# Sums of exponentials on ScalarE's accumulator, and 14 unread matmuls behind the sums of squares of six norms

## The diff under test

Every exponential of the attentions also adds its results along the free axis through ScalarE's accumulator, straight into the place where VectorE's sums went, and VectorE's sums and the drains behind them are gone. Six of the norms get 14 matmuls of 128 x 128 weights with 512 columns behind their sums of squares; they multiply the high part of the next weights with itself and write to PSUM bank 0, where nobody reads them, and the next stage overwrites them. They wait for the split of these weights alone. The norms in the first mixer, in the memory attentions and before the experts stay as they were.

```diff
--- before.py
+++ after.py
@@ -198,6 +198,9 @@
 TURNS = SLOTS * PER_SLOT
 PIECES = 6 * TURNS
 RAWS, SPLITS = 4, 4
+
+
+WARM = 14
 
 
 def first_piece(g):
@@ -833,13 +836,17 @@
             pe.drain().then_inc(met, 1)
             pe.wait_ge(met, at.step("projection copied out"))
 
-        def pe_norm(pe, at):
+        def pe_norm(pe, at, warm=0):
 
             for c in range(4):
                 pe.wait_ge(squared, 4 * at.n["norm"] + c + 1)
                 for k in (2 * c, 2 * c + 1):
                     last = mm(ps[:, 4, 0:S], cst("ones"), mix[:, k, :], start=k == 0, stop=k == KT - 1)
             last.then_inc(summed, 1)
+            if warm:
+                pe.wait_ge(lo_ready, at.value("half", scale=2) + 1)
+            for _ in range(warm):
+                mm(ps[:, 0, :], w_hi[:, half_slot(at, 0), 0:P], w_hi[:, half_slot(at, 0), 0:512], start=True, stop=True)
             at.add("norm")
 
         def x_ready(pe, at):
@@ -1702,17 +1709,17 @@
         def tensor_program(pe, at):
             pe_first_mixer(pe, at)
             pe_memory(pe, at, 0)
-            pe_norm(pe, at)
+            pe_norm(pe, at, WARM)
             pe_ff(pe, at)
-            pe_norm(pe, at)
+            pe_norm(pe, at, WARM)
             pe_diff(pe, at)
             pe_memory(pe, at, 1)
             pe_norm(pe, at)
             pe_moe(pe, at)
             for l in range(2):
-                pe_norm(pe, at)
+                pe_norm(pe, at, WARM)
                 pe_second_mixer(pe, at, l)
-                pe_norm(pe, at)
+                pe_norm(pe, at, WARM)
                 pe_ff(pe, at)
 
 
@@ -1909,7 +1916,7 @@
                 act.wait_ge(shifted, n + hd + 1)
                 for u in (2 * hd, 2 * hd + 1):
                     last = activate(ae[:, u, :], banks(4, 4)[:, u * S:(u + 1) * S], ACT.Exp, scale=q_root[:, u:u + 1],
-                                    bias=shift[:, u:u + 1])
+                                    bias=shift[:, u:u + 1], accum_out=tiny[:, 24 + u:25 + u])
                 last.then_inc(raised, 1)
 
             for c in range(ahead, 2):
@@ -2169,7 +2176,8 @@
                 for part in range(2):
                     for u in range(4):
                         o = d_exp[p % 2][part][:, u, :]
-                        last = activate(o, o, ACT.Exp, bias=d_shift[p][:, 4 * part + u:4 * part + u + 1])
+                        last = activate(o, o, ACT.Exp, bias=d_shift[p][:, 4 * part + u:4 * part + u + 1],
+                                        accum_out=d_total[p][:, 4 * part + u:4 * part + u + 1])
                 last.then_inc(d_raised, 1)
 
             def weigh_second(p):
@@ -2297,7 +2305,7 @@
                 act.wait_ge(pair_shifted, 8 * l + 4 * qb + pair + 1)
                 for u in (2 * pair, 2 * pair + 1):
                     last = activate(exps[qb][:, u, :], banks(4, 4)[:, u * S:(u + 1) * S], ACT.Exp, scale=64 ** -0.5,
-                                    bias=q_shift[qb][:, u:u + 1])
+                                    bias=q_shift[qb][:, u:u + 1], accum_out=q_total[qb][:, u:u + 1])
                 last.then_inc(pair_raised, 1)
 
             def probabilities(pair):
@@ -2594,8 +2602,6 @@
             def probabilities(hd):
                 us = slice(2 * hd, 2 * hd + 2)
                 dve.wait_ge(raised, n + hd + 1)
-                nc.vector.reduce_sum(total[:, us], ae[:, us, :], AX)
-                dve.drain()
                 nc.vector.reciprocal(total[:, us], total[:, us])
                 dve.drain()
                 nc.vector.tensor_tensor(ae[:, us, :], ae[:, us, :], scalars(total[:, us], [P, 2, S]),
@@ -3121,9 +3127,6 @@
 
             def totals(p):
                 dve.wait_ge(d_raised, p + 1)
-                for part in range(2):
-                    nc.vector.reduce_sum(d_total[p][:, 4 * part:4 * part + 4], d_exp[p % 2][part], AX)
-                dve.drain()
                 nc.vector.reciprocal(d_total[p], d_total[p])
                 dve.drain()
                 second = d_total[p].rearrange("p (u c) -> p u c", c=2)[:, :, 1]
@@ -3242,8 +3245,6 @@
             def total(qb, pair):
                 us = slice(2 * pair, 2 * pair + 2)
                 dve.wait_ge(pair_raised, 8 * l + 4 * qb + pair + 1)
-                nc.vector.reduce_sum(q_total[qb][:, us], exps[qb][:, us, :], AX)
-                dve.drain()
                 last = nc.vector.reciprocal(q_total[qb][:, us], q_total[qb][:, us])
                 if qb == 0:
                     last.then_inc(pair_summed, 1)
```

## The computation

```python
def rms_norm(x, gain):
    xf = x.astype(F32)
    y = xf * lax.rsqrt(jnp.mean(xf * xf, axis=-1, keepdims=True) + NORM_EPS)
    return (y * gain.astype(F32)).astype(x.dtype)
...
        p = jax.nn.softmax(jnp.where(visible, s + bias, NEG_INF), axis=-1)   # differential attention
        attn = p[:, :, 0] - lam * p[:, :, 1]
...
    p = jax.nn.softmax(jnp.einsum('bthd,bmhd->bhtm', q, k) * MEM_HEAD_DIM ** -0.5, axis=-1)   # memory
...
        p = jax.nn.softmax(sc, axis=-1).astype(v.dtype)   # second block
```

## Where the time went without the edit

| what | value |
|---|---|
| time, median of 3 runs | 3035.68 us (3032.42 to 3037.43) |
| profiled execution: own time, span | 3034.3 us, 3032.5 us |
| TensorE (PE) busy | 2797.1 us, 92% |
| VectorE (DVE) busy | 2255.5 us, 74% |
| ScalarE (ACT) busy | 1654.8 us, 55% |
| chain that ended last | PE 61%, DVE 17%, DMA 10%, ACT 5% |
| sums of squares of all norms (L841), median of one | 379 ns, x160 |
| sums of exponentials, memory attentions (L2597), median | 679 ns, x8 |
| sums of exponentials, differential attention (L3125), median | 944 ns, x8 |
| sums of exponentials, second mixers (L3245), median | 677 ns, x16 |

### Profiler output for the unedited kernel

The page is one execution under the profiler, slowest core; times in us unless marked ns, Lnnn a source line. Parts: engine busy times, 40 slices in busy tenths (PEclk is TensorE's granted clock), DMA queues, the critical chain, the costliest instruction groups (busy, mean ns, idle before and its releaser), DMA issues.

```text
span 3032.5 us, 44388 instructions
## 1 busy us (share of the span) xinstructions
PE 2797.1 (92%) x18550; PEld 2492.7 (82%) x18550; DVE 2255.5 (74%) x2582; ACT 1654.8 (55%) x1580; POOL 0.2 (0%) x4
## 2 busy tenths in 40 slices
PE   7646899999899899999999999999999899999999
PEld 6635799998789788888888888888887689988999
DVE  6988445556554688888888888888888667876687
ACT  4201454345554577777677776767776554345443
POOL 0000000000000000000000000000000000000000
PEclk9878899999999899999999999999999999999999
DMA  5100344554243699999999999999999545544453
GB/s 194 53 1 16 110 143 139 185 187 127 85 145 115 234 353 346 349 357 348 358 338 356 355 339 354 339 351 347 351 356 347 201 140 167 181 140 135 149 186 130
DMA packets 238008, 690.46 MB, mean 228 GB/s; under 512 B 10608, under 2 KB 169456, under 8 KB 178416
## 3 DMA queue, kind: packets, MB, share of 16 engines
q1 hardware_dynamic: 235728, 685.52, 63.1%
q10 hardware_dynamic: 2080, 2.10, 0.2%
HBM read 686.53 MB, written 1.05 MB: 227 GB/s over the span
## 4 chain that ended last, share of the span: by engine, by line
PE 61%; DVE 17%; DMA 10%; ACT 5%; DVEq 3%; issue 3%; PEld 0%; PEldq 0%; SPq 0%; ACTq 0%
PE ps L781 18%; PE ps L783 17%; PE ps L782 17%; DMA ring<-moe 10%; DVE w_lo L3341 3%; DVE more_lo L3341 3%; PE ps L841 1%; DVE w_lo L1771 1%; PE ps L1607 1%; DVEq L2460 1%; ACT w_hi L1723 1%; DVE mix L2491 1%; ACT w_hi L1755 1%; ACT arena L1720 1%; DVE act_lo L3382 1%
## 5 line engine op out<-in xcount | busy, mean ns | idle before, releaser
L1771 DVE TENSOR_TENSOR w_lo<-ring,w_hi 128x1024 fp32r<-128x1024 f32 x362 | 437.7, 1223 | 311.3 <-ACT w_hi L1755 306.8
L1755 ACT ACTIVATE w_hi<-ring 128x1024 fp32r<-128x1024 f32 x362 | 380.8, 1057 | 478.9 <-PE ps L783 462.5
L781 PE MATMUL ps<-x_hi,w_hi 128*128 128x256 f32 x1952 | 565.6, 290 | 33.3 <-DVE x_lo L2485 14.2
L782 PE MATMUL ps<-x_lo,w_hi 128*128 128x256 f32 x1952 | 559.5, 287 | 0.0
L783 PE MATMUL ps<-x_hi,w_lo 128*128 128x256 f32 x1952 | 559.2, 286 | 0.0
L3341 DVE TENSOR_TENSOR w_lo<-ring,w_hi 128x2048 fp32r<-128x2048 f32 x232 | 523.4, 2285 | 25.0 <-ACT w_hi L1723 23.7
L1723 ACT ACTIVATE w_hi<-ring 128x2048 fp32r<-128x2048 f32 x232 | 445.2, 1920 | 177.1 <-DMA ring<-moe 167.2
L781 PEld LDWEIGHTS ps<-x_hi,w_hi 128*128 128x128 f32 x1952 | 381.8, 196 | 41.0 <-issue 34.7
L782 PEld LDWEIGHTS ps<-x_lo,w_hi 128*128 128x128 f32 x1952 | 382.2, 196 | 0.4
L783 PEld LDWEIGHTS ps<-x_hi,w_lo 128*128 128x128 f32 x1952 | 381.7, 196 | 0.0
L1723 ACT ACTIVATE more_hi<-ring 128x2048 fp32r<-128x2048 f32 x115 | 220.7, 1919 | 143.6 <-DMA ring<-moe 136.5
(11 more groups left out here) (380 smaller groups left out, 5070.8 us busy)
## 6 DMA issues: line engine op xcount, KB each, us to landing
ring<-moe SPq DMA_DIRECT2D x347, 1024.0 KB, 6.9
more_raw<-moe SPq DMA_DIRECT2D x115, 1024.0 KB, 7.1
ring<-ffn_w_up SPq DMA_DIRECT2D x44, 1024.0 KB, 5.1
ring<-ffn_w_down SPq DMA_DIRECT2D x22, 1024.0 KB, 4.9
ring<-xa_w_kv SPq DMA_DIRECT2D x16, 1024.0 KB, 5.4
ring<-w_in SPq DMA_DIRECT2D x16, 1024.0 KB, 5.9
ring<-da_w_qkv SPq DMA_DIRECT2D x12, 1024.0 KB, 5.2
ring<-ff_w_gate SPq DMA_DIRECT2D x11, 1024.0 KB, 5.4
```

The lines of the kernel that those rows point to most:

```text
L781: mm(o, lhs[0], rhs[0], start=start, stop=False)
L782: mm(o, lhs[0], rhs[1], start=False, stop=False)
L1755: nc.scalar.activation(w_hi[:, half_slot(at, half), :], ring[:, s_, half * 1024:half * 1024 + 1024], ACT.Copy).then_inc(hi_ready, 1)
L1771: nc.vector.tensor_tensor(w_lo[:, i, :], ring[:, s_, half * 1024:half * 1024 + 1024], w_hi[:, i, :], ALU.subtract).then_inc(lo_ready, 1)
```

## On the chip

New time over old: 0.9949, so faster.

| | before | after |
|---|---|---|
| time, median of 4 runs each | 3034.75 us (3032.42 to 3037.43) | 3019.06 us (3016.59 to 3022.94) |
| ratio of after to before, 95% interval | | 0.9949 (0.9934 to 0.9964) |
| profiled execution: own time, span | 3034.3, 3032.5 us | 3022.94, 3021.2 us |
| PE, DVE, ACT busy | 2797.1, 2255.5, 1654.8 us | 2802.7, 2233.7, 1660.2 us |

The kernel became 15.7 us faster, 0.5%. The chain spends 9.6% of the span before and 11.2% after in transfers of the experts' weights, and the code of the experts is the same, so this part of the difference is not put down to the change.

The account below looks back on a forecast made before the run. The prediction took TensorE to pace the kernel where the change acts, its granted clock not always full. It summed -8 + 2.5 - 2 - 3 to about -10.5 us, giving 3025 us, range 3016 to 3032.

Parts of the forecast that it names:

- Sums of exponentials: Attentions: sums leave VectorE, ScalarE's small instructions take back most; 2 us gained in the differential attention, 1.5 us each second mixer.
- Clock behind four norms: Norms before both kinds of feed-forward and the differential attention: unread matmuls hold the clock, giving back some 1.9 us each.
- Fit of the 14 matmuls: Behind a norm's sums of squares: 14 unread matmuls cost about 3.2 us at full rate, just fitting the 3.4 us gap.
- The way to a slower kernel: Unread matmuls at low clock overrun every gap by 2 to 3 us, accumulator costs as much as sums; about 3042 us.
- Charge before the second mixers: Two norms before the second mixers: unread matmuls stand in front of the products, costing 1 to 1.5 us each, 2.5 us.
- Memory attentions: Memory attentions: nothing counted for moving the sums of exponentials off VectorE, since TensorE is busy throughout.

## Looking back

### Why the time fell, and more than the middle of the forecast

**The main cause is the accumulator in the attentions; the unread matmuls are the smaller part.** With the accumulator alone the kernel took 3024.36 us against 3037.9 in the same comparison (ratio 0.9954, 0.9937 to 0.9970), with the unread matmuls alone 3027.84 us (0.9974, 0.9961 to 0.9986); the whole change gave 0.9949 (0.9934 to 0.9964). The intervals of the two parts overlap, and the order of the shares rests on the traces: there the accumulator alone shortened the six stages behind the norms with unread matmuls (three feed-forwards, the differential attention, two second mixers) by 11.8 us and the unread matmuls by 5.1 us; the whole change shortened them by 15.9 us. The range of the forecast, 3025 us (3016 to 3032), held the 3019.06 us, but with nearly equal shares: 5 us from the attentions and 5.5 us net from the norms. That the total lay inside the range is partly luck, as the steps below show.

**Sums of exponentials: right mechanism, too small a size, because ScalarE's price was set too high.** The forecast charged ScalarE with a small instruction for each exponential, said that this takes back most of what the sums cost, and kept 2 us for the differential attention and 1.5 us for each second mixer. By its own figures (four head pairs at 1.22 us and a drain of a like size, 32 exponentials) that is about 0.24 us an exponential. With the accumulator alone these stages fell by 4.5, 3.2 and 3.5 us. The small instruction is there, but most of it lies under its neighbours. ScalarE in the first second mixer, before and then after the change (start us, us, engine, line, what):

```profile
2466.65 3.35 ACT L1720 ACTIVATE arena<-ps,tiny 128x256 f32<-128x256 f32 x8 [0.43 <-DVE tiny L3239]
```

```profile
2466.22 0.47 ACT L1727 ACTIVATE arena<-ps,tiny 128x256 f32<-128x256 f32 x1 [0.43 <-DVE tiny L3242]
2466.59 0.19 ACT L1727 ACTIVATION_READ_ACCUMULATOR arena<-ps,tiny 128x1 f32 x1
2466.68 0.47 ACT L1727 ACTIVATE arena<-ps,tiny 128x256 f32<-128x256 f32 x1
2467.04 0.20 ACT L1727 ACTIVATION_READ_ACCUMULATOR arena<-ps,tiny 128x1 f32 x1
```

A readout of 0.19 us starts 0.10 us before its exponential ends, and the next exponential starts 0.10 us before the readout ends. One exponential follows the other every 0.45 us (the eighth starts at 2469.38); before, eight of them filled 3.35 us, about 0.41 each ((3.35 - 0.50) / 7, 0.50 us being the length of one). So about 0.05 us an exponential here. The Trainium skill, "ScalarE: Activation LUTs", section "What ACT_TABLE_LOAD costs", says that ACTIVATEs issued back to back overlap by about 93 ns; the 0.10 us of this trace agrees, for the readouts too.

In the differential attention, VectorE's two sums of a head pair stood on the chain for about 1.9 us: 1.22 us from 740.00, then 0.59 us in which the drain waits for the second sum, not the like size that the forecast assumed, and 0.07 us to the next instruction. ScalarE's stretch on the chain, which holds the eight exponentials of the first pair, grew by 0.74 us (0.09 us an exponential). The chain before, and then after the whole change:

```profile
732.29 3.36 ACT arena L1720 x9
...
741.22 0.59 DVEq L3126
```

```profile
729.85 4.10 ACT arena L1727 x17
```

That leaves 1.9 - 0.74 = 1.1 us a pair, an estimate of 4.6 us for four pairs, against 4.5 measured. In the second mixers VectorE hardly paused: it was busy for 20.5 of the 22.8 us from the first maximum to the last scaling (2465.69 to 2488.53). Eight sums of 0.68 us, 5.4 us, went from its queue, its waits for ScalarE grew from 0.8 to 3.2 us, and this stretch fell to 19.6 us (2465.25 to 2484.84), 3.3 us, about as much as the stage with the accumulator alone (3.2 us).

**Clock behind four norms: right mechanism, about twice too large.** The forecast took 1.9 us back at each of four norms. With the unread matmuls alone the feed-forwards fell by 0.9, 1.1 and 1.5 us and the differential stage by 0.7 us. The clock did what was forecast: with them the windows behind all four showed 1.00, with the accumulator alone 0.78 to 0.85. The step that failed was to price the low clock by the products missing from the window, as if each could have run earlier. The first products also wait for VectorE, which brings a pair of low parts every 1.4 us, as the lines of VectorE in the feed-forward after the change show:

```profile
488.42 0.69 DVE L2493 TENSOR_TENSOR x_lo<-mix,x_hi 128x512 fp32r<-128x512 f32 x1
489.02 0.88 DVE L2499 SCALAR_TENSOR_TENSOR mix<-h,small_sb,rstd 128x256 f32<-128x256 f32 x2
489.81 0.69 DVE L2493 TENSOR_TENSOR x_lo<-mix,x_hi 128x512 fp32r<-128x512 f32 x1
```

Six products use a pair. At the full rate of 0.12 us they take 0.7 us, so TensorE idles until the next pair; in this trace the second pair's products start at 490.55, 4.7 us behind the end of the sums, and before they started 4.7 us behind them too (490.86 against 486.13). TensorE there, before and then after:

```profile
490.86 0.58 PE L781 MATMUL ps<-x_hi,w_hi 128*128 128x256 f32 x1
```

```profile
490.55 0.38 PE L784 MATMUL ps<-x_hi,w_hi 128*128 128x256 f32 x1 [0.35 <-DVE x_lo L2493]
```

Only the products from there on could be brought forward. Twelve of them took 2.69 us before and 1.53 us after, 1.2 us less, and the stage became 0.9 us shorter. The Trainium skill, "TensorE: Matmul & The Clock Gate", Part 1, says of this clock that "the default state is throttled, and activity releases the throttle"; the trace agrees: before, behind 3.4 us without matmuls, the products came every 0.12 us at first and then every 0.21 us until 493.37, and after, where the unread matmuls had filled that time, every 0.12 us but for the waits for VectorE.

**Fit of the 14 matmuls: right.** They were priced at 3.2 us at the full rate against a gap of 3.4 us. They took 3.19 to 3.21 us on the chain, and in the first feed-forward TensorE still waited 0.24 us for the first low parts. The way to a slower kernel, an overrun of 2 to 3 us at the low clock at each norm, did not happen.

**Charge before the second mixers: wrong.** The forecast charged 1 to 1.5 us each for matmuls that stand in front of products that are nearly ready. Without the unread matmuls at these two norms alone, from the end of the sums to the end of the products on the unsplit input it took 10.23 us in the first mixer (10.25 with them) and 10.99 in the other (10.25 with them). In the first, the last four of those products waited for VectorE to scale the last pair and ended 6.67 us behind the sums; started later, all 16 ran in one go in 3.49 us and ended 6.68 us behind them. In the other they ran partly at the low clock, 5.38 us against 3.47 us behind the unread matmuls. So these two gave 0 and 0.7 us by this comparison of single traces. That the net of all norms was forecast at 5.5 us and came out at 5.1 is luck: the gain of the four norms was 4.2 us instead of 8, and the loss of 2.5 us did not come; instead the second mixers fell by 0.4 and 0.5 us, and in the second of them 1.6 us that were gained in front were lost again in the attention, where the granted clock fell to 0.83 in one stretch of 10 us.

**Memory attentions: right.** The sums left VectorE there too, and their stages hardly changed (121.5 us before and 121.9 after in the first, 119.0 and 118.6 in the second): TensorE was busy throughout the attention, 40.00 of 40.00 us from 400 to 440 us of the trace before.

**Not settled.** The sums of squares of the second mixers took 5.1 to 6.6 us in the five traces, by how long they ran at the low clock, ahead of the unread matmuls of that norm. In the other mixer this is 1.5 us of the 5.5 us between the traces of before and after (6.60 against 5.11). There the two kernels with unread matmuls before the mixer show 5.11 and 5.25 us, and the three without them 6.37 to 6.64, although the sums run ahead of these matmuls; in the first mixer there is no such order (5.43 and 5.86 with, 5.12 to 5.84 without). What moves it was not found, so 0 and 0.7 us may be too little for these two norms.

### What to carry to other kernels

A low clock cost this kernel only the work that could have started earlier: count the operands' arrival before pricing a low clock by the products that are missing from a window. For filler matmuls, compare their length at the full rate with the gap they fill; where the products behind them waited for operands anyway, a filler in front cost nothing here (10.25 against 10.23 us). Where VectorE was on the chain of an attention, sums of exponentials by ScalarE's accumulator were cheap even where ScalarE was on the same chain (0.74 us for eight exponentials against 1.9 us for their sums).

### What the runs showed of the hardware that was not expected

The granted clock can fall while the records show TensorE busy. With the accumulator alone, in the memory attention of layer 2, whose code between these points is the same as before (window, us, PE busy (instructions), granted clock, DMA, GB/s):

```profile
905.00:907.00 2.00, 2.00 (x20) 1.00 0.91 304
907.00:910.00 3.00, 3.00 (x14) 0.61 0.34 121
910.00:915.00 5.00, 5.00 (x29) 0.89 0.00 0
```

What ran there were 32 matmuls of a single column (904.65 to 908.40 on the chain). The 16 matmuls behind them took 4.95 us instead of the 3.56 us in the other kernels' traces, 1.4 of the 2.7 to 3.1 us by which that stage was longer (121.72 us instead of 118.6 to 119.0). In the memory attention of layer 1 the same 16 matmuls took 4.9 to 5.1 us in all five traces, in layer 2 only in this one. That the single columns are the cause is not shown: the same 32 matmuls ran in layer 2 of the other four kernels, and there the 16 behind them took 3.56 us. The memory attentions are not among the six stages whose times were added up.
